# Turning the attention's operands with SyncE's transposing DMAs instead of TensorE

## The edit

Every turn becomes a transposing DMA from SBUF to SBUF, all issued by SyncE: 17 for x (up to 128x1024), 85 for the rotated q and k (mostly 128x512), 48 for outputs (128x256) and 160 for probabilities, two for each pair of blocks, one for each half of its heads (128x256 or 128x512). TensorE's transposes and the PSUM-to-SBUF copies of ScalarE and VectorE go. The freed PSUM bank 6 becomes a third projection bank. V gets a column of ones for each head, so that the product with V gives the softmax denominators too; the exponentials keep their accumulated sums for the dilation-1 group alone. Rings deepen: probabilities and their turned form 2 to 3, rotated tiles 3 to 4, strided rows 4 to 6, strided q, k and V blocks 8 to 12. The rope table is loaded in twelve parts into three buffers to make room. A strided pair starts one step later (97 steps). Cut to its core:

```diff
-    QKD = A.alloc([4, 8, 128], BF16)
-    VD = A.alloc([8, 256], BF16)
+    QKD = A.alloc([4, ND, 128], BF16)
+    VD = A.alloc([ND, 260], BF16)
+    VN = A.alloc([4, 390], BF16)
...
-    P = [A.alloc([2, 512], BF16) for _ in range(2)]
-    PTt = [A.alloc([2, 512], BF16) for _ in range(2)]
-    row = [A.alloc([1, 264], F32) for _ in range(4)]
+    P = [A.alloc([8, 128], BF16) for _ in range(3)]
+    PTt = [A.alloc([8, 128], BF16) for _ in range(3)]
+    row = [A.alloc([1, 264], F32) for _ in range(6)]
...
         def _(sp):
...
+            def turn_x(tb):
+                n = 128 if tb < NB else NTS
+                sp.wait_ge(d_xs[tb % 4], 16 * (tb // 4 + 1))
+                sp.dma_start_transpose(out=xT[:, 0:8, tb * 128:tb * 128 + n], in_=xst[tb % 4][0:n, 0, :]).then_inc(d_xt[tb % 4], 16)
...
+            for tb in range(4):
+                turn_x(tb)
             for s in range(NSTEP):
...
+                if s <= 12:
+                    turn_x(4 + s)
+                for pc in roped:
+                    if pc["qt"] == s:
+                        n, nr, r_ = pc["ntok"], pc["rope_n"], pc["r"]
+                        sp.wait_ge(o_add, r_ + 1)
+                        if pc["ring"] and slot_pairs(pc["ring"]):
+                            sp.wait_ge(p_s, 2 * slot_pairs(pc["ring"]))
+                        sp.dma_start_transpose(out=pc["dst"], in_=Rb[r_ % 4][0:n, 0, 0:nr]).then_inc(d_q[r_ % 4], 16)
...
+                for pr in pairs:
+                    if pr["ot"] == s:
+                        i, j = pr["i"], pr["job"]
+                        sp.wait_ge(v_ob, vob(pr))
+                        dst = obT[:, 0:2, j * 128:(j + 1) * 128] if pr["g"] == "0" else oaT[:, 2 * pr["a"]:2 * pr["a"] + 2, j * 128:(j + 1) * 128]
+                        sp.dma_start_transpose(out=dst, in_=Ob[(i - 32) % 6][:, 0, :]).then_inc(d_o[(i - 32) % 6], 16)
+                pr = pair_at.get(s - 1)
+                if pr:
+                    i, nk = pr["i"], pr["nk"]
+                    if i >= 3:
+                        sp.wait_ge(p_pv, i - 2)
+                    for half in range(2):
+                        sp.wait_ge(a_ex, 2 * i + half + 1)
+                        sp.dma_start_transpose(out=PTt[i % 3][:, 2 * nk * half:2 * nk * (half + 1), :],
+                                               in_=P[i % 3][:, 2 * nk * half:2 * nk * (half + 1), :].rearrange("p a b -> p (a b)")).then_inc(d_pt[i % 3][half], 16)
...
         def _(pe):
...
-                for pc in roped:
-                    if pc["qt"] == s:
-                        n, nch = pc["ntok"], pc["rope_n"] // 128
-                        o = t_slot(("q", pc["r"]))
-                        pe.wait_ge(o_add, pc["r"] + 1)
-                        for c in range(nch):
-                            ins = pe.transpose(o[:, c * 128:c * 128 + n], Rb[pc["r"] % 3][0:n, 0, c * 128:(c + 1) * 128], idb[0:n, 0:n])
-                        ins.then_inc(p_t, 1)
-                pr = pair_at.get(s - 1)
-                if pr:
-                    i, nk = pr["i"], pr["nk"]
-                    for half in range(2):
-                        pe.wait_ge(a_ex, 2 * i + half + 1)
-                        for q in range(2 * nk):
-                            ins = pe.transpose(bank_bf(2 + 2 * (i % 2) + half)[:, q * 128:(q + 1) * 128], P[i % 2][:, half, q * 128:(q + 1) * 128], idb[:, :])
-                        ins.then_inc(p_pt, 1)
...
+                    nv = 64 if pr["g"] == "0" else 65
                     for half in range(2):
-                        pe.wait_ge(v_pt if pt_on(pr, half) == "v" else a_pt, n_pt[pt_on(pr, half)][(i, half)])
+                        pe.wait_ge(d_pt[i % 3][half], 16 * (i // 3 + 1))
```

More of the change, by code:

```diff
@@ L171, in proj_attn @@
     QS, VS, oaT, obT = K.QS, K.VS, K.oaT, K.obT
+    ND = 12
     A.at(0)
@@ L175, in proj_attn @@
     wN = A.alloc([8, 1536], BF16)
-    rope = A.alloc([33, 192], F32)
-    QKD = A.alloc([4, 8, 128], BF16)
-    VD = A.alloc([8, 256], BF16)
+    ropeD = [A.alloc([4, 192], F32) for _ in range(3)]
+    ropeS = A.alloc([1, 192], F32)
+    QKD = A.alloc([4, ND, 128], BF16)
+    VD = A.alloc([ND, 260], BF16)
+    VN = A.alloc([4, 390], BF16)
     off_n = A.off
     QKN = A.alloc([9, 4, 128], BF16)
-    VN = A.alloc([4, 384], BF16)
     end_n = A.off
@@ L187, in proj_attn @@
     Bt = [A.alloc([1, 512], F32) for _ in range(2)]
-    Rb = [A.alloc([1, 512], BF16) for _ in range(3)]
+    Rb = [A.alloc([1, 512], BF16) for _ in range(4)]
     kst = [A.alloc([1, 512], F32) for _ in range(3)]
-    P = [A.alloc([2, 512], BF16) for _ in range(2)]
-    PTt = [A.alloc([2, 512], BF16) for _ in range(2)]
-    row = [A.alloc([1, 264], F32) for _ in range(4)]
-    mrg = [A.alloc([2, 264], F32) for _ in range(2)]
-    stN = A.alloc([4, 3, 8], F32)
+    P = [A.alloc([8, 128], BF16) for _ in range(3)]
+    PTt = [A.alloc([8, 128], BF16) for _ in range(3)]
+    row = [A.alloc([1, 264], F32) for _ in range(6)]
+    mrg = [A.alloc([3, 264], F32) for _ in range(2)]
+    stA = A.alloc([4, 2, 4], F32)
     Um = A.alloc([2, 256], F32)
@@ L201, in proj_attn @@
     nsinkb = A.alloc([1, 8], F32)
-    nM = [A.alloc([1, 4], F32) for _ in range(2)]
     w3 = [A.alloc([3, 4], F32) for _ in range(2)]
@@ L206, in proj_attn @@
     c3 = [A.alloc([3, 4], F32) for _ in range(2)]
+    nM = [A.alloc([1, 4], F32) for _ in range(2)]
     esA = A.alloc([4, 2, 4], F32)
@@ L212, in proj_attn @@
     STEP_S2, STEP_S1, STEP_N = 32, 34, 37
-    NSTEP = 95
+    NSTEP = 97
     def cols_d4(i):
@@ L273, in proj_attn @@
         pc["r"] = r_
-        pc["qt"] = pc["step"] + (1 if pc["step"] < STEP_S2 else 2)
+        pc["qt"] = pc["step"] + 1
     def count(f):
@@ L314, in vcols, with q_ready @@
         if pr["g"] == "A":
-            return half * 64
-        return (128 if pr["g"] == "0" else 0) + (2 * x + half) * 64
-    def pt_on(pr, half):
+            return half * 65
+        return (130 if pr["g"] == "0" else 0) + (2 * x + half) * 65
+    def q_ready(pr):
         if pr["g"] == "D":
[L320 to L325, removed]
-        for half in range(2):
[L327 to L344, removed]
-        for pc in roped:
-            if pc["qt"] == s:
[L347 to L357, removed]
-        else:
-            st_, k = STEP_N + 3 * pr["job"] + (1 if pr["g"] == "0" else 2), 0
-        return t_of[("q", [pc for pc in at_step[st_] if pc["rope_n"]][k]["r"])]
+            st_ = pr["job"]
+        else:
+            st_ = STEP_N + 3 * pr["job"] + (1 if pr["g"] == "0" else 2)
+        return [pc for pc in at_step[st_] if pc["rope_n"]][0]["r"]
     def v_of(pr):
@@ L376, in proj_attn @@
     d_snk, d_mk = K.sem("d_snk_p"), K.sem("d_mk_p")
-    d_rope = [K.sem("d_rope0_p"), K.sem("d_rope1_p")]
+    d_rope = [K.sem("d_rope%d_p" % q) for q in range(3)]
+    d_xt = [K.sem("d_xt%d_p" % q) for q in range(4)]
+    d_q = [K.sem("d_q%d_p" % q) for q in range(4)]
+    d_pt = [[K.sem("d_pt%d_%d_p" % (q, h)) for h in range(2)] for q in range(3)]
+    d_o = [K.sem("d_o%d_p" % q) for q in range(6)]
     d_xs = [K.sem("d_xs%d_p" % q) for q in range(4)]
@@ L381, in proj_attn @@
     d_ks = [K.sem("d_ks%d_p" % q) for q in range(3)]
-    d_row = [K.sem("d_row%d_p" % q) for q in range(4)]
+    d_row = [K.sem("d_row%d_p" % q) for q in range(6)]
     d_mrg = [K.sem("d_mrg%d_p" % q) for q in range(2)]
-    p_t, a_t, p_pj, v_rp, a_v, o_add, o_k = K.sem("p_t_p"), K.sem("a_t_p"), K.sem("p_pj_p"), K.sem("v_rp_p"), K.sem("a_v_p"), K.sem("o_add_p"), K.sem("o_k_p")
-    p_s, v_rm, v_mx, a_ex, p_pt, v_pt, a_pt, p_pv, v_o = (K.sem("p_s_p"), K.sem("v_rm_p"), K.sem("v_mx_p"), K.sem("a_ex_p"), K.sem("p_pt_p"), K.sem("v_pt_p"),
-                                                     K.sem("a_pt_p"), K.sem("p_pv_p"), K.sem("v_o_p"))
+    p_pj, v_rp, a_v, o_add, o_k, o_one = K.sem("p_pj_p"), K.sem("v_rp_p"), K.sem("a_v_p"), K.sem("o_add_p"), K.sem("o_k_p"), K.sem("o_one_p")
+    p_s, v_rm, v_mx, a_ex, p_pv, v_o = K.sem("p_s_p"), K.sem("v_rm_p"), K.sem("v_mx_p"), K.sem("a_ex_p"), K.sem("p_pv_p"), K.sem("v_o_p")
     v_ns, v_es, a_es, v_de, v_rc, v_ob = K.sem("v_ns_p"), K.sem("v_es_p"), K.sem("a_es_p"), K.sem("v_de_p"), K.sem("v_rc_p"), K.sem("v_ob_p")
@@ L404, in negm, with den0, rope_of @@
     def negm(pr):
-        return row[pr["i"] % 4][:, 0, 260:264] if pr["g"] == "D" else stN[:, pr["job"] % 4, (0 if pr["g"] == "0" else 1 + pr["a"]), 0:4]
-    def den(pr):
-        return row[pr["i"] % 4][:, 0, 256:260] if pr["g"] == "D" else stN[:, pr["job"] % 4, (0 if pr["g"] == "0" else 1 + pr["a"]), 4:8]
+        if pr["g"] == "D":
+            return row[pr["i"] % 6][:, 0, 260:264]
+        return mrg[pr["job"] % 2][:, 2, 260:264] if pr["g"] == "0" else stA[:, pr["job"] % 4, pr["a"], :]
+    def den0(j):
+        return mrg[j % 2][:, 2, 64:260:65]
+    def rope_of(ti, n):
+        return ropeS[0:n, 0, :] if ti < 0 else ropeD[(ti // 4) % 3][0:n, ti % 4, :]
     def vob(pr):
@@ L415, in proj_attn @@
     head4 = lambda ap: ap.rearrange("p (h d) -> p h d", h=4)
```

(158 more changed lines are left out.)

105 lines of the change are left out of this document (36 added, 69 removed).

## What the kernel has to compute

```python
qa, ka, va, qb, kb, vb, ga, gb = _project(x, w_in)          # x @ w_in
qa, ka, qb, kb = _rope(qa, pos), _rope(ka, pos), _rope(qb, pos), _rope(kb, pos)
s = _band_scores(qa.reshape(n, t, A_KV_HEADS, A_GROUP, HEAD_DIM), ka, A_WINDOW)
p = _sink_softmax(s, _sink_logits(sink_a))                  # branch A: 8 query heads, window 128, sinks
oa = _band_values(p, va).reshape(n, t, A_Q)
for g, (win, dil) in enumerate(B_DIL):                      # (128,1), (512,4), (2048,16), 4 heads each
    qg, kg, vg = (_stride_split(z[:, :, hs], dil) for z in (qb, kb, vb))
    s = _band_scores(qg[:, :, :, None], kg, win // dil)
    p, lse = _softmax_lse(s)
    outs.append(_stride_merge(_band_values(p, vg)[:, :, :, 0], n, dil))
ob = _combine_groups(outs, lses)                            # merged by softmax denominators
```

## Where the time went without the edit

| | before |
|---|---|
| time, median of 3 runs | 1559.3 us (1556.09 to 1657.13) |
| profiled execution | 1563.77 us, span 1561.9 us on the slowest core |
| cores' spans | 1539.5 to 1561.9 us |
| TensorE matmul busy | 1211.3 us (78%) |
| VectorE busy | 715.7 us (46%) |
| ScalarE busy | 673.5 us (43%) |
| GpSimd busy | 442.2 us (28%) |

### Its profile

The page is one execution under the profiler, slowest core; times in us unless marked ns, Lnnn a source line. Parts: engine busy times, 40 slices in busy tenths (PEclk is TensorE's granted clock), DMA queues, the critical chain, the costliest instruction groups (busy, mean ns, idle before and its releaser), DMA issues. The chain is left out here.

```text
span 1561.9 us, 27292 instructions; the slowest of 8 cores (1539.5 to 1561.9 us)
## 1 busy us (share of the span) xinstructions
PE 1211.3 (78%) x7907; PEld 620.8 (40%) x7907; DVE 715.7 (46%) x1469; ACT 673.5 (43%) x1698; POOL 442.2 (28%) x710
## 2 busy tenths in 40 slices
PE   2779897777774563159595959738999999999997
PEld 1456643434432332124242424324444444444443
DVE  0457556656664211003324241513666666636655
ACT  1556646666654322033525252524555555522111
POOL 2324443333333552201515151332222222100000
PEclk9999999998995785569797967758999999999999
DMA  9763220000001999994303020015655644113331
GB/s 182 104 115 124 93 61 19 19 15 15 23 15 27 128 140 149 137 187 74 108 1 108 0 88 1 28 44 55 81 64 74 82 42 40 16 68 118 112 118 68
DMA packets 133008, 114.93 MB, mean 74 GB/s; under 512 B 55254, under 2 KB 115778, under 8 KB 132546
## 3 DMA queue, kind: packets, MB, share of 16 engines
q0 software_dynamic: 111120, 64.70, 31.0%
q1 hardware_dynamic: 21746, 48.49, 9.8%
HBM read 141.09 MB, written 28.10 MB: 108 GB/s over the span
## 5 line engine op out<-in xcount | busy, mean ns | idle before, releaser
L1625 PE MATMUL psum<-arena 128*128 128x512 bf16 (+1 forms) x1760 | 316.9, 344 | 2.0 <-DMA arena<-wup 2.0
L562 PE MATMUL psum<-arena 128*128 128x512 bf16 (+3 forms) x952 | 220.2, 369 | 6.2 <-ACT arena L669 4.9
L1625 PEld LDWEIGHTS psum<-arena 128*128 128x128 bf16 x1760 | 148.7, 98 | 170.3 <-issue 5.7
L678 ACT ACTIVATE arena<-psum,arena 128x256 bf16<-128x256 f32 (+1 forms) x320 | 140.9, 453 | 151.8 <-DVE arena L845 78.7
L1642 PE MATMUL psum<-arena 128*128 128x512 bf16 (+1 forms) x748 | 165.0, 384 | 4.3 <-DVE arena L1722 3.3
L1734 DVE SCALAR_TENSOR_TENSOR arena<-arena 128x512 f32<-128x512 f32 x88 | 66.1, 751 | 130.5 <-ACT arena L1697 120.3
L562 PEld LDWEIGHTS psum<-arena 128*128 128x128 bf16 (+1 forms) x952 | 95.8, 119 | 73.0 <-issue 31.3
L1448 DVE TENSOR_TENSOR arena<-psum,arena 128x512 f32<-128x512 f32 (+1 forms) x80 | 44.6, 594 | 173.0 <-PE psum L1346 166.9
L838 DVE TENSOR_REDUCE arena<-psum 128x2 f32<-128x512 f32 (+1 forms) x160 | 90.4, 606 | 58.3 <-PE psum L616 58.2
L1642 PEld LDWEIGHTS psum<-arena 128*128 128x128 bf16 (+1 forms) x748 | 74.1, 99 | 94.2 <-issue 9.0
L1689 ACT COPY arena<-psum 128x512 f32<-128x512 f32 x88 | 51.6, 587 | 126.3 <-PE psum L1625 103.3
(11 more groups left out here) (207 smaller groups left out, 1910.5 us busy)
## 6 DMA issues: line engine op xcount, KB each, us to landing
arena<-cb POOLq DMA_DIRECT2D x64, 256.0 KB, 16.5
arena<-wup POOLq DMA_DIRECT2D x44, 256.0 KB, 6.2
arena<-xp SPq DMA_DIRECT2D x16, 512.0 KB, 4.1
h_scr<-arena POOLq DMA_DIRECT2D x16, 512.0 KB, 3.0
arena<-h_scr SPq DMA_DIRECT2D x16, 512.0 KB, 4.1
y_p<-arena SPq DMA_DIRECT2D x16, 512.0 KB, 2.9
arena<-wdn POOLq DMA_DIRECT2D x11, 512.0 KB, 8.5
cb_p<-arena SPq DMA_DIRECT2D x21, 256.0 KB, 2.2
```

Source lines behind the costliest of these rows:

```text
L562: ins = pe.matmul(bank(pc["i"] % 2, pc["n"], 0, 0, pc["ntok"]), pc["x"](kc), pc["W"][:, kc, pc["c0"]:pc["c0"] + pc["n"]], start=(kc == 0), ...
L678: ins = act.activation(out=P[i % 2][:, half, x * nk * 128:(x + 1) * nk * 128], in_=bank(2 + 2 * (i % 2) + half, nk * 128, x * nk * 128), f ...
L1625: ins = pe.matmul(bank(2 * (c % 4) + part, TT_), wu[j % 3][:, kc, part * 128:(part + 1) * 128], hTv[:, kc, t0:t0 + TT_], start=(kc == 0), ...
```

## On the chip

The edit cost 4.1% of the run time.

The kernel became slower: 1620.43 us, median of 4 runs (1617.58 to 1625.93), against 1558.3 us. The ratio is 1.0413, with a 95% interval of 1.0394 to 1.0433. Runs in which the cores of one die ran at a lower granted clock than the others are left out of every ratio here; some runs of the kernel before and of each experiment were such.

The account below looks back on a forecast made before the run. The prediction took TensorE to set the pace in the later part of the prompt's attention. It summed 1559 - 43 (later part) - 10 (strided part) + 10 (start) = 1516 us, range 1430 to 1690 us.

Parts of the forecast that it names:

- The added DMAs cost nothing on the path: Whole attention stage: about 310 transposing DMAs, some 34 MB on one queue; deeper buffers leave a step or more for landing.
- The later part gains 0.9 us a step, 43 us: Later part of attention: without TensorE's turning and ScalarE's copies, 48 steps save 0.9 us each, 43 us.
- The premise that TensorE set the pace there: Later part of attention: TensorE busy 120.9 of 156 us, against 96.7 on VectorE and 98.0 on ScalarE.
- The strided part gains 10 us: Strided part: 34 steps lose less turning and give perhaps 0.3 us each, 10 us.
- The start, where turning x stands behind the loads of weights and x, costs 10 us: Start of the kernel: weights and x fill the DMA engines, so turning x behind them adds 10 us.
- The named way to a slower kernel: Late steps: 256-byte packets at about 80 ns make 8.3 us instead of 5.8, ending near 1720 us; slower by over 2%: 0.38.
- The clock may take part of it back: TensorE: less activity may lower its clock from the 0.90 granted, taking back part of the gain; no size given.

## Looking back

### Why the prediction was wrong

The forecast was 1516 us, from 1559 minus 43 us in the later part, minus 10 us in the strided part, plus 10 us at the start. Measured were 1620 us.

The main cause is the issue time of the transposing DMAs on SyncE's queue. Each of the 310 holds it for about 1.2 us (those of x, early on, for up to 3.9), nearly whatever it turns, against 0.38 us for a plain store: by an estimate some 372 us of issue in a stage of 555 us. With four of them in a step of the later part the queue never rests. The number that shows it: with the two DMAs of a pair's probabilities joined into one, same bytes and 80 DMAs fewer, the kernel took 1560.9 us instead of 1620.4, level with the kernel before. With the number kept and half the bytes of the probabilities left out it stayed at 1619.7 to 1623.8 us (ratio to before 1.0406, against 1.0413). Of the 60 us, 48 came back in the later part: there the queue's issue is why the forecast gain did not come. The 58 us by which the stage ends later arose before that, in the strided part and at the start. There the same join gave back 12.5 us on the slowest core (21 us in the median of the cores), x turned by TensorE 15 us (19), and some 25 us are not undone by both together.

**The added DMAs cost nothing on the path, because a plain store lands in 1.9 us and the buffers leave a step for it: the step that failed.** The landing was judged well: 2.4 us in the median in the later part. But the time to landing was the wrong question. A transposing DMA has a second price, the time for which it holds its in-order queue, and that was not in the sum. Four a step make 5.2 us with their gaps, and with the loads of every third step 5.6 us a step on average. The old step of 5.8 us left room for no gain.

**The later part gains 0.9 us a step, 43 us: wrong, it gained nothing.** The expected relief came: the score matmuls wait no longer for ScalarE's copies, and ScalarE's busy time from 312 to 468 us fell from 98.0 to 51.1 us. It turned into a new wait, 34.3 us of the products with V for turned probabilities. With the queue relieved by one DMA a pair, the later part took 232 us instead of 280. So the size, 0.9 us a step, was about right (1.0 us came out), once the queue let it. The premise that TensorE set the pace there is not borne out: in the kernel before, from 312 to 468 us, four cores at a granted clock of 0.98 or 0.99 had 109 to 111 us of matmuls and four at 0.90 or 0.91 had 117 to 121 us, and the later part took 279.1 to 280.1 us on the former and 278.3 to 280.6 us on the latter. The size was in part luck.

**The strided part gains 10 us: wrong.** It ended at 275.5 us instead of 217.2. A strided step has one DMA for q and k, two for probabilities and two or three plain ones, about 5 us of queue, where the kernel before went at 4.3 us a step. Here the old step was shorter than the new queue's, so this part lost outright: from 120 us on a row was stored every 5.4 us. The new schedule also has an extra step there.

**The start, where turning x stands behind the loads of weights and x, costs 10 us: right in kind, too small.** With x alone turned by TensorE again the kernel took 1604.3 to 1604.8 us, so this costs about 20 us in all. The DMA engines were full from 39 to 117 us (share 1.14), turned x landed after 8.3 us in the median, its issues stretched to 3.9 us at worst, and x's own loads waited 71.1 us for staging buffers.

**The named way to a slower kernel, small packets that fill the DMA engines and 1720 us: right in direction, wrong in mechanism.** The packets are small, but one took 46.1% of 156 us times 16 over 49795, about 23 ns and not 80. The 80 ns came from plain packets of 1481 bytes on average, more than five times as long. (The 1720 us don't follow from it either: 2.5 us more in each of 48 steps are 120 us, so about 1680, and the rest had no term.) The DMA engines were at 0.47 in the later part. Only at the start, up to 117 us, were they full, with the loads of weights and x.

**The clock may take part of it back: left without a number, small in the later part, large in the strided one.** From 312 to 468 us TensorE's granted clock was 0.84 instead of 0.90 on the slowest core, and a projection matmul took 453 instead of 421 ns in the mean, about 7 us over 216 of them, at a time when TensorE waited anyway. In the strided part it was 0.98 to 1.00 on all eight cores before, with TensorE busy 136.8 of 156 us, and 0.84 to 0.87 after, with TensorE busy 140.5 of 204 us and waiting for turned tiles in between. While the clock is at 0.50, eight matmuls of 128x512 take 3.60 us instead of 1.92. A mean of 0.85 over 204 us is 61 us at that level, so by an estimate up to 31 us are lost by it, if TensorE sets the pace in all of them.

The Trainium skill, "Advanced Engine Details and Errata", section "X-Bar Transpose (TRN2)", says that transposing DMAs are as fast as regular ones. On landing the trace agrees: 2.4 us, beside 2.4 us for the 132 KB loads in the same stretch. On the hold of the issuing queue the two differ: 1.2 us against 0.38 us, and here that decided.

What stays open: with both x on TensorE and one DMA a pair, the strided part still ends at 242.9 us against 217.2. The first candidate is the clock: it was 0.86 to 0.91 there on the eight cores, over 181 us, which is by the same estimate up to 16 to 25 us. The queue (issuing for 60 of 80 us), a fuller DMA (share 0.76 against 0.43) and the schedule's extra step are the others; no run separated them.

### What to carry to other kernels

Price a DMA three times: the time that it holds the in-order queue that issues it, the time to landing, and its share of the DMA engines. Add the first over all that one queue issues in a step, and compare it with the step, in each part of the kernel by itself: here the step was 5.8 us in one and 4.3 us in the other. Where an engine is made to wait, look at its granted clock too. Where the hold doesn't depend on size, make each DMA as large as the data allows, even if it starts later: here one DMA in place of two, though it waits for the second half's exponentials, gained 60 us. And keep transfers that free a staging buffer out of a stretch in which bulk loads fill the DMA engines. The Trainium skill, "DMA: Bandwidth & Descriptors", section "Rules for kernel authors", has the same rule, to coalesce many small transfers into one; the 60 us of the joined DMAs agree.

### What the runs showed of the hardware

- A transposing DMA's hold of SyncE's queue hardly depends on its size: 1.18 us with half the columns, 1.21 us with 128x256 or 128x512, 1.22 us (median of 80) with up to 128x1024. A plain store of 132 KB took 0.32 to 0.38 us, a plain load of 132 KB 0.43 us.
- Under full DMA engines (share 1.14) the hold grows: the 17 DMAs that turn x took 1.23 to 3.91 us to issue, and 2.7 to 14.4 us to land.
- A packet of SyncE's queue in the later part, nearly all of them of such DMAs and 282 bytes in the mean, took 23 ns of an engine.
- TensorE's granted clock in the strided part was 1.00 with matmuls in 136.8 of 156 us and 0.85 with matmuls in 140.5 of 204 us. It stood at 0.50 in stretches of a few microseconds; one of them began in a wait of 3.9 us for a DMA.
